# Decay differences of a state-space scan: rows broadcast by DMA against rows made by TensorE in PSUM

## The chip, the cores and the metric

One core of a Trainium2 chip runs the whole program. The metric is the device time of one execution in microseconds (us). Engines are called PE (TensorE), DVE (VectorE), ACT (ScalarE), POOL (GpSimd) and SP (SyncE); each runs its own instruction list in order, and they meet at semaphores only.

## The reference, cut to what matters

Two layers of a hybrid encoder over 256 tokens of 1024 features. A layer is differential attention beside a bidirectional Mamba-2 scan (SSD), then a mixture (PEER) in which each token gathers 128 rows of two tables.

```python
def segsum(a):
    cs = jnp.cumsum(a, axis=-1)
    diff = cs[..., :, None] - cs[..., None, :]
    ...
def ssd_scan(x, dt, a_neg, bm, cm):      # 32 heads, 8 groups of 4 heads, chunks of 128 tokens
    a_cs = jnp.cumsum(a, axis=-1)
    decay_in = jnp.exp(segsum(a))
    cb = jnp.einsum('bclgn,bcsgn->bgcls', cc, bc)
    y_diag = jnp.einsum('bgrcls,bcsgrp->bclgrp', cb[:, :, None] * decay_in, xs)
    ...
```

For every head the kernel thus needs a 128x128 matrix exp(F[l] - F[s]), where F is the running sum of a over a chunk of 128 tokens. F[s] differs by partition. F[l] runs along the free axis and must be the same on all 128 partitions: it is a row, broadcast over the partitions. There are 4 such tiles a group (t = 0 to 3: two directions by two chunks), each for 4 heads, so 128x512, and two cross-chunk tiles (t = 4, 5) which use the rows of t = 1 and t = 2 again.

## The kernel before, in words

All arithmetic is float32. The scan of a layer goes over 8 groups of 4 heads, and the order of work on each engine is written out by hand. Names used below, for group g:

- half(c, u): the first or second half of a weight chunk's projection, 16 matmuls 128x256 (L388). Ten halves (five chunks of z and of the gates) stand beside groups 0 to 4, two in each; the two halves of the first z chunk stand ahead of the groups.
- cb(g): c_times_b, two matmuls 128x256 (L512).
- y(g): 24 matmuls 128x64 (L544); it waits for m_ready(g).
- turn(g): four transposes of y (L554), after ACT has copied y out of PSUM (L753).
- differences (L1074, DVE): four tensor_scalar a tile (128x128) make F[l] - F[s], clipped at 0, in m_mat. block_exps (L760, ACT) takes exp in place, cross_exps (L772, ACT) makes t = 4 and 5 from the same rows, four activations a tile.
- decay_times_cb (DVE): two masks (L1081, L1082), four multiplications 128x512 (L1087), one 128x1024 (L1090), then m_ready(g).
- After the groups: L560 sums squares of y on PE (16 matmuls 128x256), L373 projects z.

PE's list for group g is: half(u=0), cb(g+1), y(g), half(u=1), turn(g). In groups 5 to 7 there are no halves. The rows F[l] come this way before: four small matmuls a layer put them in one bank (L477, L478), DVE copies it (L1037), POOL stores it to DRAM (L1311), and 16 transfers a layer of 512 KB read it back to all 128 partitions into three buffers fbuf (L1322). Parameters are read where they lie, in par_all.

One float32 matmul of the program leaves two records in the trace, so a count of x32 is 16 matmuls.

Of the kernel before, what the change touches and what calls it, by code (L numbers as in the profile page):

```python
# [21 lines left out]
P = 128  # L22
# [88 lines left out]
def encoder_kernel(nc, x, positions, consts, params, w_stream, w_dt, keys_t, norm2_rows, final_row,  # L111
                   peer_uv, out):
    with ExitStack() as ctx:
        rows_dram = nc.dram_tensor("cs_rows_dram", (DEPTH, 2 * SH, TB * P), F32, kind="Internal").ap()
        base = [(nc.sbuf_base + 63) // 64 * 64]
        end = nc.sbuf_usable_end

        def place(at, name, shape, dt=F32):

            size = int(np.prod(shape[1:])) * 4  # L120
            assert at + size <= end, (name, at + size, end)
            return nc.alloc_sbuf_tensor_at(name, shape, dt, offset=at), (at + size + 31) // 32 * 32

        def fixed(name, shape, dt=F32):
            t, base[0] = place(base[0], name, shape, dt)
            return t
# [7 lines left out]
        sin_t = fixed("sin_t", [P, SEQ])  # L134
        par_all = fixed("par_all", [P, DEPTH, NPAR])
        wdt_all = fixed("wdt_all", [P, DEPTH, KD * 2 * SH])
        ssq = fixed("ssq", [P, TB])
# [15 lines left out]

        def param_of(L):
            return lambda name, i=0, n=None: layer_param(L, name, i, n)

        def layer_param(L, name, i, n):
            a = PARAM[name][0] + i
            return par_all[:, L, a:(PARAM[name][1] if n is None else a + n)]

# [15 lines left out]
        cbm, at = place(at, "cbm", [P, 2, 6, P])  # L176
        fbuf, at = place(at, "fbuf", [P, 3, HPG, TB, P])
        y_grp, at = place(at, "y_grp", [P, 2, TB, HPG * SP_])
# [17 lines left out]

        o_view = fbuf[:, 0:2].rearrange("p n r b l -> p (n r b l)").rearrange("p (b h e) -> p b h e", b=TB, h=HEADS)
        cs_rows, _ = place(temps + 20480, "cs_rows", [P, TB, P])

# [32 lines left out]
        def once(name):  # L232
            return ctx.enter_context(nc.semaphore(name))
# [8 lines left out]
        trig_step = once("trig_step")  # L242
        trig_ready = once("trig_ready")
        x_ready = sem("x_ready", TB)
        alog_exp = sem("alog_exp", 1)
# [32 lines left out]
        xt_empty = sem("xt_empty", 8)  # L278
        rows_done = sem("rows_done", 1)
        rows_copied = sem("rows_copied", 1)  # L280
        rows_stored = sem("rows_stored", 16)
        f_loaded = [once(f"f_loaded{i}") for i in range(3)]
        cb_done = sem("cb_done", GROUPS)
# [32 lines left out]
        stored = once("stored")  # L316

        F_UNITS = 2 * GROUPS

        def unit(L, g, d):  # L320
            n = F_UNITS * L + 2 * g + d
            return n % 3, 16 * (n // 3 + 1)

# [21 lines left out]
        def _(pe):  # L345
# [5 lines left out]
            for L in range(DEPTH):  # L351
# [139 lines left out]
                for c in range(2):  # L491
                    chunk_wait(C_ATT + c)
                    wait(rows_copied, 1, L)
                    project(c % 2, lambda k: attT[:, k, :], 2 * c, mix_full)


                def turn_x(i):
# [6 lines left out]
                    ins.then_inc(xt_full.sem, 1)  # L504


                def c_times_b(g):
# [13 lines left out]
                for i in range(4, 8):  # L521
                    turn_x(i)
                half(C_Z, 1, M_Z + 1)
                wait(xt_empty, 8, L)
                c_times_b(0)
                beside = [C_Z + 1, C_Z + 2, C_Z + 3, C_GSSM, C_GSSM + 1]
                for g in range(GROUPS):
                    p = g % 2
                    if g < len(beside):
                        half(beside[g], 0, M_Z + 2 + 2 * g)  # L530
                    if g + 1 < GROUPS:
                        c_times_b(g + 1)
                    pe.wait_ge(m_ready.sem, m_ready.at(L, g + 1))
# [99 lines left out]
        def _(act):  # L633
# [11 lines left out]
            def gained(m0, gain, L):  # L645
                param = param_of(L)
# [14 lines left out]

            for L in range(DEPTH):
                param = param_of(L)
# [98 lines left out]
                def cross_exps(g, t):  # L762

                    d, b, col = (0, 1, HPG * g) if t == 4 else (1, 0, SH + HPG * g)
                    if g >= 2 and t == 4:
                        act.wait_ge(y_done.sem, y_done.at(L, g - 1))
                    slot, landed = unit(L, g, d)
                    act.wait_ge(f_loaded[slot], landed)
                    if g == 0:
                        wait(cums_copied, 1, L)  # L770
# [102 lines left out]
        def _(dve):  # L873
# [31 lines left out]

            for L in range(DEPTH):
                param = param_of(L)
                st = Steps(dve, dve_step, L)

# [14 lines left out]

                dve.wait_ge(x_ready.sem, x_ready.at(L, 1))
                lam4 = param("lam").rearrange("p (n c d) -> p n c d", n=2, c=2)
                step(dve.tensor_tensor(lamp[:], lam4[:, :, 0, :], lam4[:, :, 1, :], ALU.mult))
# [92 lines left out]
                for h in range(HEADS):  # L1020
# [43 lines left out]
                def differences(g, ts):  # L1064
                    p = g % 2
                    if g >= 2 and ts[0] == 0:
                        dve.wait_ge(y_done.sem, y_done.at(L, g - 1))
                    for t in ts:
                        d, b = divmod(t, 2)
                        slot, landed = unit(L, g, d)  # L1070
# [231 lines left out]
        def _(pool):  # L1302
# [5 lines left out]
            for L in range(DEPTH):  # L1308

                wait(rows_copied, 1, L)  # L1310
                pool.dma_start(rows_dram[L], cs_rows[0:2 * SH].rearrange("p b l -> p (b l)")).then_inc(rows_stored.sem, 16)  # L1311
                pool.wait_ge(rows_stored.sem, rows_stored.at(L, 16))
                wait(bank_full, M_ATT + 4, L)
                for n in range(F_UNITS):
                    g, d = divmod(n, 2)
                    if n >= 3:
                        gf, df = divmod(n - 3, 2)
                        pool.wait_ge(diff_ready.sem, diff_ready.at(L, 4 * gf + 2 * df + 2))
                        pool.wait_ge(offexp_done.sem, offexp_done.at(L, 2 * gf + df + 1))
                    row = d * SH + HPG * g  # L1320
                    slot, _ = unit(L, g, d)
# [108 lines left out]
```

## Time and profile before

| | |
|---|---|
| three runs | 2565.88, 2567.01, 2567.66 us (median 2567.01) |
| the profiled execution, its own time | 2567.66 us |
| its span | 2565.8 us |
| PE busy | 2153.8 us (84% of the span) |
| DVE, ACT, POOL busy | 1329.9, 768.5, 516.3 us |
| scan of layer 0, from the first y to the last square sum | 354.5 to 486.8 us |

The span is what the profile covers; the execution's own time is 1.86 us longer. A busy PE is not one at its peak, since ends of matmuls are modelled. The chain of work that ended last names at each moment what the end of the program hung on: where it runs through PE without a gap, more PE work is more time.

### The profile page before, as it was taken

The numbers are of one execution on the slowest core, as the hardware profiler recorded it, in microseconds if no ns is written. First come the engines' busy times: TensorE is split into PE (matmuls) and PEld (weight loads), VectorE is DVE, ScalarE is ACT, GpSimd is POOL, SyncE is SP. The second block draws the span as 40 slices with busy tenths as digits, with TensorE's granted clock in tenths as the row PEclk, the third lists the DMA queues.
The fourth block names the chain that finished last, engine by engine and source line by source line (L and its number), as shares of the span: only waits on it lengthen the run. The fifth ranks groups of instructions, "written<-read, shape, count | busy, mean of one in ns | idle before, by whom it ended". The sixth has DMA issues, their size and how long they took to land.

```text
span 2565.8 us, 22284 instructions
## 1 busy us (share of the span) xinstructions
PE 2153.8 (84%) x7864; PEld 1374.5 (54%) x7864; DVE 1329.9 (52%) x3223; ACT 768.5 (30%) x2043; POOL 516.3 (20%) x550
## 2 busy tenths in 40 slices
PE   5989999989877777777788999999897777777776
PEld 5678899858322222222275888988572223322322
DVE  1266354412776666765404772552146676667644
ACT  2034245301423333233211431651123323333232
POOL 0000000001533333333200000000024333333331
PEclk9999999899999999999999999999999999999999
DMA  4333443145999999999732334423359999999996
GB/s 155 117 111 131 173 154 148 75 154 220 406 422 421 421 421 421 422 421 421 326 131 98 132 132 157 165 107 118 137 215 422 421 421 421 421 421 422 421 421 272
DMA packets 90400, 705.27 MB, mean 275 GB/s; under 512 B 10000, under 2 KB 10128, under 8 KB 15792
## 3 DMA queue, kind: packets, MB, share of 16 engines
q0 software_dynamic: 78400, 553.81, 52.3%
q1 hardware_dynamic: 11168, 146.36, 15.1%
q10 hardware_dynamic: 720, 3.67, 0.4%
q8 instruction: 62, 1.02, 0.2%
q14 instruction: 50, 0.41, 0.0%
HBM read 702.62 MB, written 1.18 MB: 274 GB/s over the span
## 4 chain that ended last, share of the span: by engine, by line
PE 52%; DMA 33%; DVE 7%; ACT 4%; issue 2%; POOL 2%; ACTq 0%; SPq 0%; DVEq 0%; POOLq 0%
DMA ring<-in_peer_uv,ex_i 32%; PE bank L388 22%; PE bank L626 7%; PE bank L373 6%; DVE ring L1259 4%; PE bank L594 4%; PE bank L544 3%; PE bank L575 2%; PE bank L415 2%; POOL ring L1338 2%; ACT diag L856 1%; PE bank L560 1%; PE bank L436 1%; PE bank L608 1%; PE bank L460 1%
## 5 line engine op out<-in xcount | busy, mean ns | idle before, releaser
L626 PE MATMUL bank<-ring,diag 128*128 128x512 f32 x2048 | 956.9, 612 | 315.6 <-ACT diag L856 315.6
L626 PEld LDWEIGHTS bank<-ring,diag 128*128 128x128 f32 x2048 | 373.9, 192 | 898.2 <-ACT diag L856 520.5
L1259 DVE SCALAR_TENSOR_TENSOR ring<-ring,h 128x1024 f32<-128x1024 f32 x512 | 607.1, 1223 | 442.4 <-DMA ring<-in_peer_uv,ex_i 442.4
L1338 POOL DMA_INDIRECT ring<-in_peer_uv,ex_i x512 | 497.5, 972 | 1113.3 <-PE bank L626 658.0
L388 PE MATMUL bank<-hT,w_ring 128*128 128x256 f32 x2560 | 570.8, 383 | 1.9 <-ACT hT L651 1.9
L388 PEld LDWEIGHTS bank<-hT,w_ring 128*128 128x128 f32 x2560 | 486.3, 192 | 72.8 <-issue 5.3
L843 ACT ACTIVATE gel<-act_u 128x2 f32<-128x2 f32 x256 | 52.1, 203 | 856.4 <-DVE ring L1259 856.4
L856 ACT ACTIVATE diag<-cst,wgt 128x128 f32<-128x128 f32 x512 | 177.5, 394 | 8.3
L849 ACT ACTIVATE wgt<-gel,gate_w 128x1 f32<-128x1 f32 x512 | 123.0, 287 | 9.4
L1311 POOL DMA_DIRECT2D cs_rows_dram<-cs_rows x2 | 1.3, 663 | 605.0 <-DVE cs_rows L1037 605.0
L992 DVE SCALAR_TENSOR_TENSOR c_tmp<-xbc,par_all,c_tmp 128x254 f32<-128x254 f32 (+1 forms) x256 | 112.4, 480 | 4.6
L594 PE MATMUL bank<-hT,w_ring 128*128 128x256 f32 x512 | 112.0, 379 | 2.2 <-ACT hT L651 2.2
L373 PE MATMUL bank<-zT,w_ring 128*128 128x256 f32 x512 | 110.8, 379 | 0.0
L594 PEld LDWEIGHTS bank<-hT,w_ring 128*128 128x128 f32 x512 | 96.7, 190 | 15.5 <-ACT hT L651 2.7
L373 PEld LDWEIGHTS bank<-zT,w_ring 128*128 128x128 f32 x512 | 97.3, 190 | 13.2
L942 DVE TENSOR_TENSOR rot_tmp<-bank,sin_t 128x512 f32<-128x512 f32 x16 | 11.1, 692 | 144.9 <-PE bank L407 143.7
L1322 POOL DMA_DIRECT2D fbuf<-cs_rows_dram x32 | 17.3, 541 | 291.1 <-ACT m_mat L772 162.4
L544 PE MATMUL bank<-x_fwd,m_mat 128*128 128x64 f32 x384 | 70.6, 289 | 4.0 <-DVE m_mat L1090 4.0
L544 PE MATMUL bank<-x_bwd,m_mat 128*128 128x64 f32 x384 | 67.7, 287 | 0.0
L640 ACT ACTIVATE xn<-x_tok 128x1024 f32<-128x1024 f32 x10 | 10.5, 1048 | 181.2 <-DVE x_tok L1140 170.6
L990 DVE TENSOR_SCALAR c_tmp<-xbc,par_all 128x256 f32<-128x256 f32 x64 | 23.4, 408 | 77.5 <-ACT xbc L700 77.5
L544 PEld LDWEIGHTS bank<-x_fwd,m_mat 128*128 128x128 f32 x384 | 59.9, 206 | 5.6 <-DVE m_mat L1090 4.9
(188 smaller groups left out, 1717.6 us busy)
## 6 DMA issues: line engine op xcount, KB each, us to landing
w_ring<-in_w_stream SPq DMA_DIRECT2D x68, 2048.0 KB, 7.6
fbuf<-cs_rows_dram POOLq DMA_DIRECT2D x32, 512.0 KB, 5.7
ring<-in_peer_uv,ex_i POOLq DMA_INDIRECT x512
keys<-in_keys_t ACTq DMA_DIRECT2D x2, 1024.0 KB, 4.8
x_tok<-in_x SPq DMA_DIRECT2D x1, 1024.0 KB, 5.4
g2row<-in_norm_rows ACTq DMA_DIRECT2D x2, 512.0 KB, 5.6
out<-h SPq DMA_DIRECT2D x1, 1024.0 KB, 4.0
par_all<-in_params SPq DMA_DIRECT2D x1, 643.0 KB, 6.6
```

The costliest lines, as they stand in the source:

```text
L373: ins = pe.matmul(two(b0 + j // 2)[:, j % 2, :], w[:, k, j * P:(j + 1) * P], rhs(k), start=(k == 0), stop=(k == ks - 1))
L388: ins = pe.matmul(two(m % 2)[:, j % 2, :], w[:, k, j * P:(j + 1) * P], hT[:, k, :], start=(k == 0), stop=(k == KD - 1))
L415: ins = pe.matmul(bank[m % 2][:], hT[:, k, b * P:(b + 1) * P], w[:, k, :], start=(k == 0), stop=(k == KD - 1))
L544: ins = pe.matmul(bank[5 + p][:, col:col + SP_], m_mat[:, p, t, r, :], xs[:, s, h * SP_:(h + 1) * SP_], start=(n == 0), stop=(n == 2))
L594: ins = pe.matmul(two(i % 2)[:, j % 2, :], w[:, k, j * P:(j + 1) * P], hT[:, k, :], start=(k == 0), stop=(k == KD - 1))
L626: ins = pe.matmul(bank[b0 + n][:], diag[:, PAIR * (m % 2) + s, :], ring[:, slot, DM + n * 512:DM + (n + 1) * 512], start=False, stop=True, ...
L843: act.activation(gel[:, b, j:j + PAIR], act_u[:, b, j:j + PAIR], ACT.Gelu).then_inc(gelu_done.sem, 1)
L849: ins = act.activation(wgt[:, b, j + s:j + s + 1], gel[:, b, j + s:j + s + 1], ACT.Copy, scale=gates[:, j + s:j + s + 1])
L856: ins = act.activation(diag[:, PAIR * (m % 2) + s, :], ident, ACT.Copy, scale=wgt[:, b, j + s:j + s + 1])
L992: ins = dve.scalar_tensor_tensor(out=dst, in0=src, scalar=w, in1=dst, op0=ALU.mult, op1=ALU.add)
L1259: ins = dve.scalar_tensor_tensor(out=row, in0=row, scalar=1.0, in1=h2[:, b, :], op0=ALU.mult, op1=ALU.mult, accum_out=act_u[:, b, PAIR * k ...
L1338: pool.indirect_dma_start(ring[:, PAIR * q + s, :], None, peer_uv, bass.IndirectOffsetOnAxis(ap=ex_i[:, b, j:j + 1], axis=0))\
```

## The change

The rows no longer pass through DRAM. POOL multiplies a triangular matrix by the column of a, tile by tile, into a_tri (four tiles of 128x512, one set), and PE multiplies it by a matrix of ones ("decay"), which leaves the broadcast row in bank 2 or 3 of PSUM; DVE and ACT read it there. The 32 decay matmuls of a layer are put into PE's list: eight ahead of the first half of group 0, then for group g+1 two ahead of half(u=0) and two behind it. A decay waits for POOL's tile, and for the readers of the tile that had its bank two before. Beside this, each layer's parameters are first copied by DVE from par_all to par.

```diff
-        rows_dram = nc.dram_tensor("cs_rows_dram", (DEPTH, 2 * SH, TB * P), F32, kind="Internal").ap()
+        par = fixed("par", [P, NPAR])
-        fbuf, at = place(at, "fbuf", [P, 3, HPG, TB, P])
+        a_tri, at = place(at, "a_tri", [P, 4, HPG, P])
...
@@ PE
-                wait(bank_empty, M_GATT + 4, L)
-                for b in range(TB):
-                    pe.matmul(bank[0][0:SH, b * P:(b + 1) * P], a_v[:, b, 0:SH], tri_le, start=True, stop=True)
-                    ins = pe.matmul(bank[0][SH:2 * SH, b * P:(b + 1) * P], a_v[:, b, SH:2 * SH], tri_ge,
-                                    start=True, stop=True)
-                ins.then_inc(rows_done.sem, 1)
...
+                def decay(g, t):
+                    wait(atri_ready, 4 * g + t + 1, L)
+                    if 4 * g + t >= 2:
+                        wait(diff_ready, 4 * g + t - 1, L)
+                    if t == 3:
+                        wait(offexp_done, 2 * g + 1, L)
+                    if t == 0 and g > 0:
+                        wait(offexp_done, 2 * g, L)
+                    pe.matmul(bank[2 + t % 2][:], ones, a_tri[:, t, :, :], start=True, stop=True)\
+                        .then_inc(f_done.sem, 1)
...
                 half(C_Z, 1, M_Z + 1)
+                decay(0, 0)
+                decay(0, 1)
+                decay(0, 2)
+                decay(0, 3)
                 wait(xt_empty, 8, L)
                 c_times_b(0)
                 for g in range(GROUPS):
+                    if g + 1 < GROUPS:
+                        decay(g + 1, 0)
+                        decay(g + 1, 1)
                     if g < len(beside):
                         half(beside[g], 0, M_Z + 2 + 2 * g)
                     if g + 1 < GROUPS:
+                        decay(g + 1, 2)
+                        decay(g + 1, 3)
                         c_times_b(g + 1)
@@ ACT, cross_exps(g, t)
-                    d, b, col = (0, 1, HPG * g) if t == 4 else (1, 0, SH + HPG * g)
+                    src, col = (1, HPG * g) if t == 4 else (2, SH + HPG * g)
-                    slot, landed = unit(L, g, d)
-                    act.wait_ge(f_loaded[slot], landed)
+                    wait(diff_ready, 4 * g + src + 1, L)
                     for r in range(HPG):
-                        ins = act.activation(m_mat[:, g % 2, t, r, :], fbuf[:, slot, r, b, :], ACT.Exp,
+                        ins = act.activation(m_mat[:, g % 2, t, r, :], bank[2 + src % 2][:, r * P:(r + 1) * P], ACT.Exp,
@@ DVE
+                dve.tensor_copy(par[:], par_all[:, L, :])\
+                    .then_inc(par_ready.sem, 1)
+                wait(par_ready, 1, L)
-                wait(rows_done, 1, L)
-                dve.tensor_copy(cs_rows[0:2 * SH].rearrange("p b l -> p (b l)"), bank[0][0:2 * SH, 0:TB * P])\
-                    .then_inc(rows_copied.sem, 1)
@@ DVE, differences(g, ts)
-                        dve.wait_ge(f_loaded[slot], landed)
+                        wait(f_done, 4 * g + t + 1, L)
-                            ins = dve.tensor_scalar(m_mat[:, p, t, r, :], fbuf[:, slot, r, b, :],
+                            ins = dve.tensor_scalar(m_mat[:, p, t, r, :], bank[2 + t % 2][:, r * P:(r + 1) * P],
@@ POOL
-                for n in range(F_UNITS):
...
-                    pool.dma_start(fbuf[:, slot].rearrange("p r b l -> p (r b l)"),
-                                   rows_dram[L:L + 1, row:row + HPG, :].rearrange("o r t -> o (r t)")
-                                   .broadcast_to([P, HPG * TB * P])).then_inc(f_loaded[slot], 16)
+                for g in range(GROUPS):
+                    for t in range(4):
+                        d, b = divmod(t, 2)
+                        if g >= 1:
+                            wait(f_done, 4 * (g - 1) + t + 1, L)
+                        pool.tensor_tensor(a_tri[:, t], bc(tri_ge if d else tri_le, 1, HPG),
+                                           bc(a_v[:, b, d * SH + HPG * g:d * SH + HPG * (g + 1)], 2, P), ALU.mult)\
+                            .then_inc(atri_ready.sem, 1)
```

## Rows read from the trace of the kernel before

**Rows 1.** The page's chain that ended last: shares by engine, then by line

```profile
PE 52%; DMA 33%; DVE 7%; ACT 4%; issue 2%; POOL 2%; ACTq 0%; SPq 0%; DVEq 0%; POOLq 0%
DMA ring<-in_peer_uv,ex_i 32%; PE bank L388 22%; PE bank L626 7%; PE bank L373 6%; DVE ring L1259 4%; PE bank L594 4%; PE bank L544 3%; PE bank L575 2%; PE bank L415 2%; POOL ring L1338 2%; ACT diag L856 1%; PE bank L560 1%; PE bank L436 1%
```

**Rows 2.** The chain in order of time: start us, length us, what, records

```profile
87.65 3.43 PE bank L407 x8
...
354.50 5.40 PE bank L544 x48
...
375.07 5.30 PE bank L544 x48
...
436.50 5.30 PE bank L544 x48
...
466.45 9.28 PE bank L544 x48
477.52 9.31 PE bank L560 x32
486.82 55.27 PE bank L373 x256
...
1729.44 9.33 PE bank L544 x48
```

**Rows 3.** Who waited for whom, PE alone, 328 to 487 us

```profile
PE bank L554 <- ACT y_grp L753: 2.3, 3, 0.9
PE bank L544 <- DVE m_mat L1090: 2.0, 1, 2.0
```

**Rows 4.** The page's DMA issues: KB each, median us from issue to landing

```profile
w_ring<-in_w_stream SPq DMA_DIRECT2D x68, 2048.0 KB, 7.6
fbuf<-cs_rows_dram POOLq DMA_DIRECT2D x32, 512.0 KB, 5.7
```

**Rows 5.** Timeline 295 to 350 us: start, length, instruction [idle before]

```profile
296.93 0.30 PE L477 MATMUL bank<-cst,a_v 128*32 128x128 f32 x1
...
297.49 1.97 PE L487 MATMUL bank<-cst,fbuf 128*128 128x128 f32 x16
...
329.20 0.68 DVE L1056 TENSOR_TENSOR x_fwd<-bank,dt_v 128x512 f32<-128x512 f32 x1
...
342.48 3.21 DVE L1074 TENSOR_SCALAR m_mat<-fbuf,f_col 128x128 f32<-128x128 f32 x16
...
345.70 1.03 PE L512 MATMUL bank<-xbc 128*128 128x256 f32 x4
...
347.81 1.28 ACT L772 ACTIVATE m_mat<-fbuf,off_b 128x128 f32<-128x128 f32 x4
348.99 1.14 ACT L760 ACTIVATE m_mat<-m_mat 128x512 f32<-128x512 f32 x2
```

**Rows 6.** Timeline from 450 us: DVE and ACT at the scan's end

```profile
450.14 0.69 DVE L1102 TENSOR_TENSOR zT<-zT,xbc 128x512 f32<-128x512 f32 x1
...
455.65 0.58 ACT L753 ACTIVATE y_grp<-bank 128x512 f32<-128x512 f32 x1
...
487.77 1.75 DVE L1127 RECIPROCAL r_bc<-r_bc 128x256 f32<-128x256 f32 x1 [0.48 <-ACT r_bc L809]
```

**Rows 7.** Timeline of DVE where layer 1 starts

```profile
1285.40 0.17 DVE L917 TENSOR_SCALAR rms<-ssq 128x2 f32<-128x2 f32 x1 [1.35 <-ACT xn L640]
...
1287.05 1.42 DVE L921 TENSOR_SCALAR xn<-x_tok,rstd 128x1024 f32<-128x1024 f32 x2
```

**Rows 8.** Windows: us, busy of PE, PEld, DVE, ACT, POOL, PE's granted clock, DMA

```profile
416.00:436.00 20.00, 20.00 (x120) 18.25 (x119) 9.18 (x26) 11.83 (x22) 1.07 (x2) 1.00 0.41 151
...
449.00:457.00 8.00, 7.09 (x60) 6.83 (x59) 7.09 (x18) 7.97 (x20) 0.54 (x1) 1.00 0.16 67
...
464.00:466.50 2.50, 0.50 (x5) 0.26 (x3) 2.50 (x5) 0.00 (x0) 0.00 (x0) 1.00 0.00 0
466.50:471.00 4.50, 4.50 (x27) 4.50 (x28) 1.37 (x3) 0.00 (x0) 0.00 (x0) 0.65 0.00 0
...
480.00:487.00 7.00, 7.00 (x29) 5.38 (x28) 4.07 (x15) 4.43 (x6) 0.00 (x0) 0.89 0.01 2
```

More of the change, by code:

```diff
@@ L152, in const, with param @@
             return cst[:, CONST[name][0]:CONST[name][1]]
-        def param_of(L):
-            return lambda name, i=0, n=None: layer_param(L, name, i, n)
-        def layer_param(L, name, i, n):
+        def param(name, i=0, n=None):
             a = PARAM[name][0] + i
-            return par_all[:, L, a:(PARAM[name][1] if n is None else a + n)]
+            return par[:, a:(PARAM[name][1] if n is None else a + n)]
         ident, tri_le, tri_ge, ones = const("ident"), const("tri_le"), const("tri_ge"), const("ones")
@@ L195, in encoder_kernel @@
         pos_i, _ = place(temps + 8192, "pos_i", [P, SEQ], I32)
-        o_view = fbuf[:, 0:2].rearrange("p n r b l -> p (n r b l)").rearrange("p (b h e) -> p b h e", b=TB, h=HEADS)
-        cs_rows, _ = place(temps + 20480, "cs_rows", [P, TB, P])
+        o_view = a_tri[:].rearrange("p t r l -> p (t r l)").rearrange("p (b h e) -> p b h e", b=TB, h=HEADS)
         at = arena
@@ L243, in encoder_kernel @@
         trig_ready = once("trig_ready")
+        par_ready = sem("par_ready", 1)
         x_ready = sem("x_ready", TB)
@@ L278, in encoder_kernel @@
         xt_empty = sem("xt_empty", 8)
[L279 to L282, printed above, removed]
+        atri_ready = sem("atri_ready", 4 * GROUPS)
+        f_done = sem("f_done", 4 * GROUPS)
         cb_done = sem("cb_done", GROUPS)
@@ L316, in encoder_kernel @@
         stored = once("stored")
[L318 to L322, printed above, removed]
         block = ctx.enter_context(nc.Block())
@@ L492, in _ @@
                     chunk_wait(C_ATT + c)
-                    wait(rows_copied, 1, L)
                     project(c % 2, lambda k: attT[:, k, :], 2 * c, mix_full)
@@ L645, in gained @@
             def gained(m0, gain, L):
-                param = param_of(L)
                 for j in range(4):
@@ L662, in _ @@
             for L in range(DEPTH):
-                param = param_of(L)
                 act.wait_ge(x_ready.sem, x_ready.at(L, 1))
                 squares(0, L)
+                wait(par_ready, 1, L)
                 act.activation(aneg[:], param("alog"), ACT.Exp).then_inc(alog_exp.sem, 1)
@@ L762, in cross_exps @@
                 def cross_exps(g, t):
-                    d, b, col = (0, 1, HPG * g) if t == 4 else (1, 0, SH + HPG * g)
+                    src, col = (1, HPG * g) if t == 4 else (2, SH + HPG * g)
                     if g >= 2 and t == 4:
                         act.wait_ge(y_done.sem, y_done.at(L, g - 1))
-                    slot, landed = unit(L, g, d)
-                    act.wait_ge(f_loaded[slot], landed)
-                    if g == 0:
-                        wait(cums_copied, 1, L)
+                    wait(diff_ready, 4 * g + src + 1, L)
                     for r in range(HPG):
-                        ins = act.activation(m_mat[:, g % 2, t, r, :], fbuf[:, slot, r, b, :], ACT.Exp,
+                        ins = act.activation(m_mat[:, g % 2, t, r, :], bank[2 + src % 2][:, r * P:(r + 1) * P], ACT.Exp,
                                              bias=off_b[:, col + r:col + r + 1])
@@ L906, in _ @@
             for L in range(DEPTH):
-                param = param_of(L)
                 st = Steps(dve, dve_step, L)
@@ L925, in _ @@
                 dve.wait_ge(x_ready.sem, x_ready.at(L, 1))
+                dve.tensor_copy(par[:], par_all[:, L, :])\
+                    .then_inc(par_ready.sem, 1)
+                wait(par_ready, 1, L)
                 lam4 = param("lam").rearrange("p (n c d) -> p n c d", n=2, c=2)
@@ L1308, in _ @@
             for L in range(DEPTH):
-                wait(rows_copied, 1, L)
-                pool.dma_start(rows_dram[L], cs_rows[0:2 * SH].rearrange("p b l -> p (b l)")).then_inc(rows_stored.sem, 16)
-                pool.wait_ge(rows_stored.sem, rows_stored.at(L, 16))
+                wait(a_ready, 1, L)
                 wait(bank_full, M_ATT + 4, L)
-                for n in range(F_UNITS):
[L1315 to L1321, printed above, removed]
-                    pool.dma_start(fbuf[:, slot].rearrange("p r b l -> p (r b l)"),
-                                   rows_dram[L:L + 1, row:row + HPG, :].rearrange("o r t -> o (r t)")
-                                   .broadcast_to([P, HPG * TB * P])).then_inc(f_loaded[slot], 16)
+                for g in range(GROUPS):
[6 more added lines that the diff above has]
+                            .then_inc(atri_ready.sem, 1)
                 for p in range(TB * PARTS):
```

1 line of the change is left out of this document (removed).

## The prediction, made before the change was run

> **What bounds the kernel now.** I began with the page's chain of work that ended last, its shares by engine and line [rows 1]. The gathers of the mixture (DMA) and PE carry it; none of its large lines is one that the change removes (L1322, L1074, L772), so what was taken away did not set the end. What is added is PE work, so the question is whether PE is the chain where it is added. The chain in order of time says so [rows 2]: y(1) starts at 375.07 and y(4) at 436.50, three groups in 61.4 us, 20.48 us a group. PE's own work in a group is two halves, y, cb and turn. A 128x256 matmul takes 55.27 / 128 = 0.432 us (L373, 256 records are 128 matmuls), so the halves (32) are 13.8 us, cb (2) 0.86, y 5.30, turn about 0.4: 20.4 us. That leaves nothing to wait in. The windows agree: PE is busy 20.00 of 20.00 us, DVE 9.18 and ACT 11.83 [rows 8]. The list of waits closes the case: from 328 to 487 us PE waited 4.3 us in all, every time in groups 5 to 7 or behind them [rows 3]. No wait on a transfer is among them; a weight chunk lands in 7.6 us [rows 4] and has 20.48 us to do so.
>
> Groups 5 to 7 are another regime, without halves: latencies between the engines show, and there the clock falls. From 464.0 to 466.5 PE is busy 0.50 of 2.50 us (it waits 2.0 us for L1090), and the clock granted next is 0.65, a mix of full and half, back to 0.89 only in 480 to 487 [rows 8]. So y(7) takes 9.28 us where the others take 5.30, and L560 9.31 [rows 2]. Layer 1 repeats it (y(7) 9.33 us), so each sum is made for one layer and doubled.
>
> **The change part by part.**
>
> *Decay matmuls.* 32 a layer, 128x512, float32. The nearest row is L407, the same shape, four matmuls back to back in 3.43 us: 0.857 us each, and twice the 128x256 price, 0.864, says the same [rows 2]. So 27.4 us of PE work a layer, on an engine that is the chain.
>
> *Groups 0 to 4, in the steady part.* From y(0) to y(4) there are four intervals with four decays each: 4 x 3.43 = 13.7 us. I looked for new stalls and find none: decays 2 and 3 of a group stand behind a half of 6.9 us, in which DVE needs two tiles of differences and ACT one of cross-exps; decays 0 and 1 wait for readers that ran in the group before. DVE and ACT have 11 and 8 us to spare of 20 [rows 8], and now 23.9 us for the same work.
>
> *The start.* Before, y(0) begins 8.8 us after PE leaves the second half (345.70 to 354.50), filled with cb, half, cb [rows 5, 2]. Now eight decays stand in this path: 6.86 us. Four also wait for their readers, since there are two banks. Four differences take 3.21 / 4 = 0.8 us, 0.9 with their end; four cross-exps 1.28; two block-exps 1.14 [rows 5]. Decay (0,2) needs the differences of tile 0 while only decay (0,1) runs: stall 0.3. Decay (0,3) needs those of tile 1 and then cross-exps of ACT: 0.9 + 1.3, less the 0.86 of decay (0,2), plus handing over: 1.4. Decay (1,0) needs cross-exps of t = 5, which ACT does behind two block-exps: 1.1 + 1.3, less decay (0,3) and cb (1.7): 0.6. Sum 6.9 + 2.3 = 9.1 us.
>
> *The end, y(4) to y(7).* Before, 441.80 (436.50 + 5.30) to 466.45: 24.65 us, of which 3.6 us are idle (2.0 for L1090, the rest for y copies) [rows 2, 3]. So 21.05 us are work. Add eight decays (6.9). The halves that hid the readers are gone, so in group 6 and group 7 decay 2 stalls 0.3 and decay 3 1.35, as at the start: 3.3. Two y copies stay (0.58 [rows 6] and handing over, 0.7 each): 1.4. The 2.0 us for L1090 goes, since m_ready(7) comes about 6 us after cb(7) (masks, four multiplications, one large), and y(6) with its turn fills that: PE is now later than DVE. Sum 32.6, that is +8.0 us.
>
> *The clock at the end.* With the 2.0 us gap gone, the longest idle stretch between y(4) and y(7) is 1.35 us, and decays and cb stream directly behind it. From 449 to 457 us, with 0.9 us idle, the clock stayed 1.00 [rows 8]. I take it that it stays full: y(7) 5.30 for 9.28, L560 16 x 0.432 = 6.9 and 0.3 of handing over for 9.31, the turn 0.3 shorter: -6.3 us. The other bound is 0.
> The Trainium skill, "TensorE: Matmul & The Clock Gate" (Part 1 and its table of rules), says that idle gaps between matmul bursts throttle the clock back; by it the y(7) gap is the cause, as the row shows, and new gaps of the decays could be one too, which is the rival below.
>
> *What is removed.* L477/L478 take 297.49 - 296.93 = 0.55 us of PE ahead of L487 [rows 5]: -0.55. The copy L1037, the store and the 16 broadcasts lie beside PE's work: 0, since nothing waited for them on PE [rows 3]. If that cover were not there, a broadcast would be 5.7 us [rows 4].
>
> *Reads from PSUM.* DVE reads 128x512 from PSUM in 0.68 us [rows 5] and multiplies SBUF tiles of that shape in 0.69 [rows 6]; the price of L1074 and L772 I leave as it is. Between 0 and 0.1 us more for each of four instructions would add at most 0.4 to each stall at start and end, seven of them: 0 to 3 us.
>
> *POOL's products.* 32 a layer, 128x512; the trace has no arithmetic of POOL. From below: DVE's multiplication of this shape, 0.69 us. From above, the slowest row for each element: L1127, 1.75 us for 256 columns, so 3.5 for 512 [rows 6]. PE's need is four in 23.9 us, or 6 us each. In the start, decay (1,1) comes some 7 us after decay (0,0) freed its tile, and two products must fit: up to 3.3 us each is hidden, at 3.5 it costs 0.7. I take 0. They share the time with DVE, though, which is the third rival.
> The Trainium skill, "GPSIMD Engine Reference" (section 3, measured numbers), has 4497 ns for an addition of 2048 float32 columns, so an estimate of 1.1 us here; by it the sum is the same.
>
> *The copy to par.* 643 columns; 1024 take 0.7 us [rows 7], so 0.45, at most 0.8. DVE then idles 1.35 us for ACT's squares [rows 7] and the copy lies in that: 0.
>
> Sum for a layer: -0.55 + 9.1 + 13.7 + 8.0 - 6.3 = 23.95 us; for two 47.9. Against the profiled execution's 2567.66 this is 2615.6; the median is 0.65 lower, so 2614.9.
>
> **The rivals.**
>
> *The clock falls at the end all the same* (in y(7) or in L560). For: 0.3 + 1.35 us idle around one decay is nearly the old 2.0 us gap, and y matmuls leave PE thinly used. Against: full streaming on both sides of it. Then 6.3 us a layer do not come back: 2627.5. A fall in L560 alone would cost half of that.
>
> *Decays are hidden, not slower.* Mechanism: the scan is paced by something else than PE, such as the weight stream, and decays fill PE's waits. It decides once 24 of the 27.4 us a layer are hidden; with all hidden the sum is -3.5 a layer: 2560. For: only the page's warning that busy PE is modelled. Against: a period equal to the sum of PE's work, and no wait on a transfer.
>
> *POOL and DVE get in each other's way.* POOL's products for group 7 run from decay (6,0) on, just where DVE's masks and multiplications of group 6 stand. If each of POOL's four holds DVE up by its own length at 1 to 3 us, DVE is late for the differences of group 7 by up to 4 to 5 us, past the slack; groups 0 to 4 have slack enough. At the upper price it is 5 us a layer: 2625.
> The Trainium skill, "SBUF — State Buffer" (engine ports), says that a DVE instruction with two SBUF inputs and a GpSimd one that reads SBUF lock each other out for a whole instruction; no row here shows it, as POOL only issues transfers in this trace.
>
> **How the numbers follow.** Forecast (27.4 of matmuls on the path, clock full): 0.57. Clock falls: 0.28. POOL against DVE, alone or with a fall: 0.11. Hidden: 0.04. The predicted time is 2615. The range reaches below to where most stalls at start and end (5.6 us a layer) do not show, 2606, and above to a fallen clock with PSUM reads at the dear bound, 2631. Within 0.2% (5 us, what this kernel's runs can tell from nothing) would need the hidden case at nearly its full size: faster 0.02, same 0.02, slower 0.96.
>
> **What would show it.** 64 decay matmuls at 0.86 us apiece in PE's rows; y(1) to y(4) 23.9 us apart; y(0) about 18 us after the second half; y(7) at 5.3 us with the clock 1.00 in front of L560; PE waits on L1074 and L772 of 5 to 6 us a layer, none on POOL; L921 of layer 1 as late after the last x_tok copy as now. Wrong would be: a period still near 20.5 us, PE waiting for a_tri, a decay matmul of another length, or a clock under 1.00 in y(7).

## The result, and the profile after

The changed kernel takes 2627.99 us in the median (2626.55 to 2631.36, four runs) against 2566.45 before (2565.60 to 2567.66): a ratio of 1.0242, 95% interval 1.0224 to 1.0260. That is 61.5 us slower, where 48 were forecast. The profiled execution took 2626.18 us with a span of 2624.3, which is 58.5 us more than the span before.

The chain by line; the decay matmul is L497, the halves L377, y L546 [rows 1 before]:

```profile
DMA ring<-in_peer_uv,ex_i 31%; PE bank L377 21%; PE bank L628 7%; PE bank L362 6%; PE bank L596 4%; DVE ring L1255 4%; PE bank L546 3%; PE bank L577 2%; PE bank L404 2%; PE bank L497 2%; POOL ring L1330 2%; ACT diag L854 1%; PE bank L425 1%
```

The chain in order of time through the scan of layer 0 [rows 2 before]: start, length, what, records.

```profile
297.84 27.89 PE bank L362 x128
...
343.04 0.87 PE bank L497 x2
343.94 1.14 DVE m_mat L1070 x4
...
361.05 5.30 PE bank L546 x48
...
456.69 5.30 PE bank L546 x48
...
472.60 1.28 ACT L770
473.89 1.15 ACT m_mat L770 x4
475.18 1.23 PE bank L497 x2
476.41 1.71 PE bank L505 x4
478.12 6.00 PE bank L546 x48
...
498.57 5.32 PE bank L546 x48
...
505.22 7.59 PE bank L562 x32
512.81 55.27 PE bank L362 x256
```

The start of the first decay, the end of the second half, is 342.88 in the timeline, as 345.70 was read from the timeline before; the other points are rows of the chain. Held against the rows of before, layer 0 reads so:

| stretch | before | after | change | forecast |
|---|---|---|---|---|
| second half to y(0) | 8.80 | 18.17 | +9.4 | +9.1 |
| y(0) to y(4) | 82.00 | 95.64 | +13.6 | +13.7 |
| y(4) to y(7) | 29.95 | 41.88 | +11.9 | +8.0 |
| y(7) to the projection of z | 20.37 | 14.24 | -6.1 | -6.3 |

A measure used below is the whole scan stage, from the start of the attention projection (first L373 before, first L362 after) to that of the z projection: 186.16 us before (300.66 to 486.82), 214.97 after (297.84 to 512.81), so +28.8 a layer. Layer 1 has the same +28.8 (1591.45 to 1806.41 after). Ahead of it, 0.7 us a layer are saved (L477/L478).

The list of waits of PE, 300 to 540 us of the changed kernel [rows 3 before]: in total, times, longest.

```profile
PE bank L497 <- ACT m_mat L770: 3.6, 2, 2.5
PE bank L556 <- ACT y_grp L754: 2.1, 3, 0.7
PE bank L497 <- DVE m_mat L1070: 1.5, 3, 0.5
PE bank L497 <- POOL a_tri L1313: 1.1, 1, 1.1
```

The last row is to be read with care. It is the wait in front of decay (0,3), which the code lets wait for cross-exps of ACT too. POOL's tile for the next group happened to end at the same moment. The seventh experiment shows whose it is.

Windows of the changed kernel [rows 8 before]:

```profile
468.00:478.00 10.00, 7.03 (x22) 3.87 (x21) 6.16 (x19) 6.23 (x15) 4.12 (x4) 0.90 0.01 2
478.00:486.00 8.00, 7.31 (x55) 6.85 (x54) 4.39 (x7) 1.22 (x3) 0.00 (x0) 0.91 0.00 0
...
498.00:503.00 5.00, 5.00 (x46) 5.00 (x47) 1.57 (x3) 0.00 (x0) 0.00 (x0) 1.00 0.01 3
```

The granted clock is 1.00 in y(7), as forecast. It dips ahead of y(5), which was not forecast: behind a 2.45 us gap of PE in front of decay (6,3), cb takes 1.71 us for 0.86 and y(5) 6.00 for 5.32.

### The profile page after: what moved, and what is told of

Its sections match the earlier page's. It is cut to its first block, busy times and chain, and to the rows that moved or that the text cites. A ratio compares the mean times of both kernels' runs of the same rounds, so it can differ in the third digit from the quotient of the medians.

```text
span 2624.3 us, 22565 instructions
## 1 busy us (share of the span) xinstructions
PE 2202.4 (84%) x7976; PEld 1388.8 (53%) x7976; DVE 1349.7 (51%) x3223; ACT 764.7 (29%) x2043; POOL 563.6 (21%) x580
## 4 chain that ended last, share of the span: by engine, by line
PE 54%; DMA 32%; DVE 7%; ACT 4%; issue 2%; POOL 2%; ACTq 0%; SPq 0%; DVEq 0%; POOLq 0%
DMA ring<-in_peer_uv,ex_i 31%; PE bank L377 21%; PE bank L628 7%; PE bank L362 6%; PE bank L596 4%; DVE ring L1255 4%; PE bank L546 3%; PE bank L577 2%; PE bank L404 2%; PE bank L497 2%; POOL ring L1330 2%; ACT diag L854 1%; PE bank L425 1%; PE bank L505 1%; PE bank L562 1%
## 5 line engine op out<-in xcount | busy, mean ns | idle before, releaser
L377 PE MATMUL bank<-hT,w_ring 128*128 128x256 f32 x2560 | 569.1, 382 | 1.9 <-ACT hT L652 1.9
L377 PEld LDWEIGHTS bank<-hT,w_ring 128*128 128x128 f32 x2560 | 485.7, 191 | 77.0 <-issue 10.1
L1313 POOL TENSOR_TENSOR a_tri<-cst,a_v 128x512 f32<-128x512 f32 x64 | 66.7, 1062 | 899.0 <-PE bank L470 604.3
L1070 DVE TENSOR_SCALAR m_mat<-bank,f_col 128x128 f32<-128x128 f32 x256 | 69.5, 342 | 148.6 <-PE bank L497 148.6
L992 DVE SCALAR_TENSOR_TENSOR c_tmp<-xbc,par,c_tmp 128x254 f32<-128x254 f32 (+1 forms) x256 | 112.3, 480 | 4.6
L362 PE MATMUL bank<-zT,w_ring 128*128 128x256 f32 x512 | 110.8, 379 | 0.0
L362 PEld LDWEIGHTS bank<-zT,w_ring 128*128 128x128 f32 x512 | 97.3, 190 | 13.2
L497 PE MATMUL bank<-a_tri,cst 128*128 128x512 f32 x128 | 62.7, 604 | 12.7 <-ACT m_mat L770 7.2
L546 PE MATMUL bank<-x_fwd,m_mat 128*128 128x64 f32 x384 | 66.3, 275 | 0.0
L546 PE MATMUL bank<-x_bwd,m_mat 128*128 128x64 f32 x384 | 64.7, 278 | 0.0
L990 DVE TENSOR_SCALAR c_tmp<-xbc,par 128x256 f32<-128x256 f32 x64 | 23.4, 408 | 77.7 <-ACT xbc L701 77.7
## 6 DMA issues: line engine op xcount, KB each, us to landing
ring<-in_peer_uv,ex_i POOLq DMA_INDIRECT x512, 19.4
```

The lines of the kernel that those rows point to most:

```text
L362: ins = pe.matmul(two(b0 + j // 2)[:, j % 2, :], w[:, k, j * P:(j + 1) * P], rhs(k), start=(k == 0), stop=(k == ks - 1))
L377: ins = pe.matmul(two(m % 2)[:, j % 2, :], w[:, k, j * P:(j + 1) * P], hT[:, k, :], start=(k == 0), stop=(k == KD - 1))
L497: pe.matmul(bank[2 + t % 2][:], ones, a_tri[:, t, :, :], start=True, stop=True)\
L546: ins = pe.matmul(bank[5 + p][:, col:col + SP_], m_mat[:, p, t, r, :], xs[:, s, h * SP_:(h + 1) * SP_], start=(n == 0), stop=(n == 2))
L992: ins = dve.scalar_tensor_tensor(out=dst, in0=src, scalar=w, in1=dst, op0=ALU.mult, op1=ALU.add)
L1070: ins = dve.tensor_scalar(m_mat[:, p, t, r, :], bank[2 + t % 2][:, r * P:(r + 1) * P], f_col[:, b, col:col + 1], 0.0, ALU.subtract, ALU.min)
```

## The experiments

"Scan" is the length of the scan stage in layer 0's trace; "time" the median. The kernel before, run beside them on the same chip, stood at 2566.74 (first four), 2567.49 (x5 to x9) and 2569.26 (x10).

| kernel | scan us | time us | ratio, 95% interval |
|---|---|---|---|
| before | 186.16 | 2566.5 | |
| changed | 214.97 | 2628.0 | 1.0242 (1.0224 to 1.0260) |
| x1 matmuls alone | 205.18 | 2607.0 | 1.0153 (1.0136 to 1.0170) |
| x2 table early | 212.04 | 2621.6 | 1.0214 (1.0197 to 1.0231) |
| x3 four banks | 213.97 | 2622.3 | 1.0212 (1.0195 to 1.0229) |
| x4 before, gap filled | 180.33 | 2560.0 | 0.9970 (0.9960 to 0.9980) |
| x5 no copy to par | 214.97 | 2628.0 | 1.0239 (1.0222 to 1.0256) |
| x6 narrow decays | 218.67 | 2634.3 | 1.0263 (1.0246 to 1.0281) |
| x7 narrow products | 214.85 | 2628.8 | 1.0236 (1.0218 to 1.0253) |
| x8 four banks, filled | 208.10 | 2614.1 | 1.0180 (1.0163 to 1.0197) |
| x9 before, all filled | 181.41 | 2550.6 | 0.9933 (0.9920 to 0.9947) |
| x10 four banks, all filled | 208.10 | 2604.9 | 1.0136 (1.0119 to 1.0152) |

### x1: the matmuls without their waits

```diff
 # the kernel before, PE only; at each place of a decay in the change:
+    pe.matmul(bank[2 + t % 2][:], ones, cst[:, 0:512], start=True, stop=True)
```

> The kernel before, plus the 32 decay matmuls of a layer at the places where the change puts them, on constant data, without any wait and read by nobody; rows still come by DMA. If the price of a decay matmul (0.87 us) on PE's chain carries the loss: the start gets 8 x 0.87 = 6.9 us longer, y(0) to y(4) 13.7, and at the end 6.9 fill the 2.0 us gap and keep the clock, so 6.9 - 2.0 - 6.1 = -1.2; 19.4 a layer, 2566.5 + 39 = 2605. The rest of the change's 61 us would be handing over. If instead PE waits for something else in the steady part (rival: decays hidden), under 2580. If the two-bank waits and not the matmuls make the loss (rival), it stays near 2567.

Measured: 2607.0 us; scan +19.0 a layer against 19.4 expected. Of its chain:

```profile
346.84 3.43 PE bank L508 x8
...
362.34 5.30 PE bank L554 x48
...
457.97 5.30 PE bank L554 x48
...
492.57 5.32 PE bank L554 x48
```

y(0) to y(4) takes 95.63 us, exactly the change's 95.64: in the steady part the loss is the matmuls and nothing else. y(4) to y(7) takes 34.60 us, 7.3 less than in the change, and the start 15.5 (346.84 to 362.34), 2.7 less. These 10 us a layer are the handing over: decays that wait for the readers of their bank, with the table load and the dip of the clock that the next experiment takes away. The clock stays full through y(7).

### x2: ACT's table load ahead of the wait

```diff
 # the changed kernel, ACT, behind the last gate of group 4
+                    if g == 4:
+                        act.activation(warm[:], ones[:, 0:1], ACT.Exp)
```

> The changed kernel plus one exp of a single column on ACT right behind the last sigmoid of group 4, so that the exp table is loaded ahead of the wait for the differences of group 6. If the 2.45 us gap of PE in front of decay (6,3) is 1.28 us of table load and the rest as in group 7 (1.17), and if that gap is what pulls the clock down in the cb and y(5) behind it (6.00 and 1.71 us for 5.32 and 0.86), it saves 1.3 + 1.5 = 2.8 us a layer: 2622. Rival: the clock falls there from thin work anyway, then only 1.3 a layer: 2625.

Measured: 2621.6 us, scan 2.93 us shorter (2.8 expected). The gap in front of decay (6,3) fell from 2.45 to 1.17 us, and the clock is 1.00 over the whole of group 6. First ACT's row in the changed kernel, then ACT's and PE's in x2 (both timelines), then the window of x2:

```profile
472.60 1.28 ACT L770 ACT_TABLE_LOAD   x1 [2.77 <-DVE m_mat L1070]
```

```profile
470.10 1.28 ACT L803 ACT_TABLE_LOAD   x1
...
474.15 1.10 PE L498 MATMUL bank<-a_tri,cst 128*128 128x512 f32 x2 [1.17 <-POOL a_tri L1316]
```

```profile
466.00:482.00 16.00, 13.72 (x79) 10.49 (x77) 10.37 (x26) 7.51 (x18) 4.12 (x4) 1.00 0.01 2
```

The load of the exp table stands behind the wait for the differences, so all of its 1.28 us is on the chain; the bracket says that ACT idled 2.77 us before it. One dummy exp ahead of the wait takes it off. Of 2.9 us, 1.3 are the load and the rest is the clock that no longer dips. The name POOL behind the 1.17 us is again one to distrust: the code holds decay (6,3) back for ACT's cross-exps, and PE's wait in the same place of group 7 has the same 1.17 us with ACT's name in the changed kernel.

### x3: four banks at the end

```diff
 # the changed kernel, rows of groups 6 and 7
-    bank[2 + t % 2]
+    bank[(2, 3, 0, 1)[t]]      # and the waits of decay(g, t) for the readers of that bank
```

> The changed kernel with four banks for the rows of groups 6 and 7 (two more are free once the projections are over), so that the four decays of a group need not wait for readers of the same group. If the waits on the two banks cost what the trace shows (0.52 + 2.45 + 0.53 + 1.17 us) and the clock dip 1.5, PE gains 6.2 us a layer, of which y(7) may give 0.5 back to DVE: 2628 - 11.5 = 2616. Rival: the latency chain of DVE and ACT simply ends later instead (m_ready late in y(6) and y(7)), then 2624 to 2628.

Measured: 2622.3 us where 2616 was expected, scan only 1.0 us shorter. The rows show why. The waits between decays did go, and y(4) to y(7) shrank by 7.1 us: here the half behind y(4) starts at 464.17 and y(7) at 493.61, 29.44 us, where the change has 36.58 (461.99 to 498.57). But y(7) and the square sums run at half clock again. Chain, then windows:

```profile
464.17 6.96 PE bank L380 x32
...
493.61 9.12 PE bank L562 x48
...
504.52 9.47 PE bank L578 x32
```

```profile
492.00:494.00 2.00, 1.17 (x10) 0.81 (x8) 2.00 (x4) 0.60 (x1) 0.00 (x0) 1.00 0.00 0
494.00:499.00 5.00, 5.00 (x31) 5.00 (x31) 1.07 (x2) 0.00 (x0) 0.00 (x0) 0.62 0.01 3
```

What the four banks give (7.1), the clock takes (6.1). The clock fell here behind y(6), a 0.69 us wait, the turn and 0.1 to 0.3 us more, so a gap of 2 us is not needed. My reading of the kernel before, that the 2.0 us gap alone brings the clock down, is too simple. Nor is it clear what spared the changed kernel and x1: they have the same y(6), the same 0.69 us wait and the same turn, and only the 0.1 to 0.3 us and the spacing of the decays ahead of y(6) differ. Layer 1 repeats the fall (y(7) 9.06 us).

### x4: the gap of the kernel before filled

```diff
 # the kernel before, PE, in group 7 ahead of the wait for m_ready
+                    else:
+                        for t in range(2):
+                            pe.matmul(bank[2 + t][:], ones, cst[:, 0:512], start=True, stop=True)
```

> The kernel before plus two matmuls 128x512 on constant data in front of PE's wait for m_ready(7), read by nobody: they fill 1.7 of the 2.0 us gap. If that gap is what halves the clock through y(7) and the square sums, y(7) takes 5.3 us and L560 about 7.5: 6.1 us less a layer, 2566.5 - 12 = 2554. Rival: the clock falls because the y matmuls use PE thinly, whatever the gap: then it stays at 2566.

Measured: 2560.0 us where 2554 was expected. The scan is 5.83 us shorter in each layer, for 6.1 expected; the total gives only 6.7 of the 12. The rows of y(7) and the square sums, and the projection behind the second norm:

```profile
465.51 5.59 PE bank L547 x48
...
472.42 7.60 PE bank L563 x32
...
575.28 23.23 PE bank L597 x96
```

Before, that last line (L594) takes 20.96 us; now 23.23, and 22.99 in layer 1. It takes 23.17 in the changed kernel too, 22.92 in x2 and 22.6 in x1, and 20.96 in x3, where the clock had fallen in y(7). It looks as if a fall in y(7) kept this projection at full speed, but x6 below is a counterexample: its clock is at half through y(5), y(6) and y(7), and the projection still takes 23.00 and 22.95 us. PE idles some 6 us for the second norm ahead of it in all of them, and the clock falls there in the kernel before as well (0.65 from 577 to 582 us). What differs is where it comes back: by the start of the projection before, some 4 us into it in the changed kernel:

```profile
601.00:608.00 7.00, 3.67 (x16) 3.27 (x16) 4.04 (x5) 3.79 (x11) 0.00 (x0) 0.59 0.36 151
608.00:612.00 4.00, 3.94 (x9) 3.19 (x10) 0.00 (x0) 0.00 (x0) 0.00 (x0) 0.50 0.46 123
```

So in x4 2.1 us a layer of what the scan gains are given back 90 us later. Whether the two are coupled at all these runs do not show.

### x5: the copy to par undone

```diff
-                dve.tensor_copy(par[:], par_all[:, L, :])\
-                    .then_inc(par_ready.sem, 1)
-                wait(par_ready, 1, L)
```

> The changed kernel with the parameters read from par_all again, no copy to par. If the copy lies in DVE's 1.35 us wait for ACT's squares, nothing changes: 2628, and the scan takes the same 215.0 us (start of the attention projection to start of the z projection). Rival: the copy delays the norm at the start of layer 1 by its own 0.5 us and more: up to 1 us less, which only the trace can show.

Measured: 2628.0 us, scan 214.97. The copy costs nothing.

### x6: decays of 16 columns

```diff
 # the changed kernel, decay(g, t)
+                    n = 512 if g == 0 else 16
-                    pe.matmul(bank[2 + t % 2][:], ones, a_tri[:, t, :, :], start=True, stop=True)\
+                    pe.matmul(bank[2 + t % 2][:, 0:n], ones, a_tri[:, t].rearrange("p r l -> p (r l)")[:, 0:n],
+                              start=True, stop=True)\
```

> The changed kernel with 16 columns for 512 in each decay matmul from group 1 on: every wait and every semaphore stays, and the rest of the row is left as it was (so the decay factors of groups 1 to 7 are not computed). If the matmul's length carries the steady part, y(1) to y(4) go back to about 20.7 us apart; there and at the start 16 + 4 times 0.8 us are saved, in groups 6 and 7 about half of it, since the readers stay on the path: 19 us a layer with the clock kept, 2590; with the clock falling in y(7) as it did before the change 2598. Rival: the waits carry the loss, then above 2615.

From group 1 on this kernel makes only the first 16 columns of each row, so its results are not the right ones; its time is what counts here. Measured: 2634.3 us, slower than the change, where 2590 to 2598 was expected. The expectation missed. Chain, waits of PE (320 to 540 us), windows:

```profile
381.82 5.30 PE bank L548 x48
...
403.19 5.30 PE bank L548 x48
...
451.23 6.96 PE bank L377 x32
...
466.16 10.15 PE bank L548 x48
...
496.40 10.15 PE bank L548 x48
...
516.94 3.24 PE bank L362 x15
```

```profile
PE bank L498 <- DVE m_mat L1072: 5.7, 4, 3.2
```

```profile
462.00:480.00 18.00, 14.67 (x64) 14.07 (x64) 8.63 (x22) 5.61 (x15) 1.04 (x1) 0.52 0.01 1
480.00:520.00 40.00, 36.94 (x159) 33.66 (x159) 18.92 (x46) 12.37 (x25) 0.00 (x0) 0.62 0.05 12
```

In the steady part the expected thing happens: y's are 21.37 us apart (381.82 to 403.19) instead of 23.91, a gain of 10.2 us over four intervals. But once the halves are over, PE has only waits, cb and y's matmuls of 64 columns, and the clock falls to half from about 462 us until the square sums. y(5), y(6) and y(7) take 10.15 us each, and the end (y(4)'s end to the z projection) grows from 50.8 to 65.7. This could be read as the full decay matmuls having held the clock up as dense work, but the run does not show it by itself: with short decays PE also waits longer. The fall sets in during a wait of 3.18 us in front of decay (6,3), with one of 1.16 us just ahead of it, where the change has 2.45 and 0.52. What the run does show is that the clock then stays at half through three y's whose waits are 1.7 us at most.

### x7: products of 16 columns

```diff
 # the changed kernel, POOL: 4 columns of each of the four heads
+                        n = P if g == 0 else 4
-                        pool.tensor_tensor(a_tri[:, t], bc(tri_ge if d else tri_le, 1, HPG),
+                        pool.tensor_tensor(a_tri[:, t, :, 0:n], bc((tri_ge if d else tri_le)[:, 0:n], 1, HPG),
```

> The changed kernel with 16 columns for 512 in POOL's products from group 1 on (so the rows of groups 1 to 7 are not computed rightly). The list of waits names POOL for 1.1 us in front of decay (0,3), and DVE's multiplications of group 0 take 4.18 us for four instead of 2.50 while POOL multiplies. If POOL is off PE's path, and the 1.1 us is ACT's, the scan stays at 215.0 us within 0.3 and the time at 2628. Rival: POOL's hold on DVE costs the chain, then 1 to 5 us less a layer: 2618 to 2626.

Here too the rows of groups 1 to 7 are left unfinished. Measured: 2628.8 us, scan 214.85: POOL is off the path. The timeline of x7 around decay (0,3), then the multiplications of DVE in x7 and in the changed kernel:

```profile
350.77 1.10 PE L497 MATMUL bank<-a_tri,cst 128*128 128x512 f32 x2 [1.11 <-ACT m_mat L770]
...
353.73 2.53 DVE L1083 TENSOR_TENSOR m_mat<-m_mat,cbm 128x512 f32<-128x512 f32 x4
```

```profile
350.38 4.18 DVE L1083 TENSOR_TENSOR m_mat<-m_mat,cbm 128x512 f32<-128x512 f32 x4
...
350.67 2.75 POOL L1313 TENSOR_TENSOR a_tri<-cst,a_v 128x512 f32<-128x512 f32 x2 [1.03 <-PE bank L497]
```

The same 1.11 us wait is there although POOL's products for the next group now take 0.22 us each, and it bears ACT's name: it always was ACT's. And the hold between POOL and DVE is real: 4.18 us beside POOL's products, 2.53 without, and POOL's two take 2.75 instead of 2.04. It falls where DVE has slack, beside the multiplications of group 0; from group 2 to group 5 four of them take 2.50 us in the changed kernel.

### x8: four banks, and one filler behind y(6)

```diff
 # x3, PE, ahead of the wait for ACT's copy of y
+                    if g == 6:
+                        pe.matmul(bank[6][:], ones, cst[:, 0:512], start=True, stop=True)
```

> The four-bank variant of the changed kernel plus one matmul 128x512 on constant data behind y(6), read by nobody, in the 0.7 us in which PE waits for ACT's copy. In the four-bank run the clock fell to 0.5 in y(7) (9.1 us) though PE had idled no longer than 0.7 us. If dense work behind y(6) keeps the clock, y(7) and the square sums give 6.1 us a layer back and the later projection takes 2.2 back again (20.96 to 23.2): 2622.3 - 7.8 = 2614.5. Rival: the clock falls all the same: 2622.5.

Measured: 2614.1 us (2614.5 expected), scan 208.10. The row of y(7), which was 9.12 in x3:

```profile
493.66 5.58 PE bank L562 x48
```

One dense matmul of 0.86 us, in a wait of 0.7, is worth 5.9 us in the scan of each layer (213.97 to 208.10) through the clock.

### x9: the kernel before with every long wait of PE filled

```diff
 # x4, and in PE's list:
+                if L > 0:
+                    fill(7, 3)        # seven matmuls 128x512 into bank 3
                 turn_normed(0)
...
                 scores(0)
+                fill(9, 4)
...
+                fill(6, 5)
                 turn_normed(1)
```

> The kernel before with matmuls 128x512 on constant data, read by nobody, at four places where PE waits: two in front of y(7) as in the fourth experiment, nine behind the first scores of attention (PE idles 9 us there), six ahead of the second norm's transposes (6.0 us idle), seven ahead of those of layer 1 (6.8 us idle). Each set is shorter than the wait that it fills. Clock kept through y(7): 5.8 us a layer; no slow stretch in the projection behind it, and the transposes of the second norm 1.5 us shorter; 2.2 a layer in the first half of attention; 3 us at the start of layer 1: 2566.5 - 22 = 2544. Rival: each stretch that is kept at full clock is paid for by a fall elsewhere, as 2.2 us were in the fourth experiment: 2555 to 2560.

Measured: 2550.6 us, 17 us faster than the kernel before, and the fastest version of all (22 were expected). The clock is 1.00 in the windows that were slow (122 to 135 us had 0.80 before, 570 to 580 had 0.68), and the projection behind the second norm and the first one of layer 1 (57.55 before) are at full speed:

```profile
122.00:135.00 13.00, 11.55 (x48) 6.23 (x47) 8.00 (x26) 2.56 (x10) 0.00 (x0) 1.00 0.00 0
```

```profile
572.60 20.96 PE bank L605 x96
...
1283.17 55.52 PE bank L392 x256
```

The clock is not full everywhere in this kernel, and the place is telling. The scan of layer 0 takes 181.41 us, that of layer 1 180.33. In layer 0 the clock dips ahead of y(6), in a stretch to which the fillers add nothing, behind a y copy that PE waits 0.92 us for: the turn takes 1.12 us for 0.66 and cb 1.71 for 0.86. Chain, then the window:

```profile
453.52 1.71 PE bank L519 x4
455.22 5.64 PE bank L554 x48
```

```profile
445.00:457.00 12.00, 11.08 (x78) 10.48 (x77) 10.95 (x32) 10.92 (x27) 0.54 (x1) 0.86 0.13 46
```

The same matmuls with the same waits run at full clock in layer 1 of this kernel and in both layers of x4 and of the kernel before. So what PE does in the stretch itself does not decide alone where the clock falls. Another sign: the first projection of layer 0, which no edit touches, takes 55.52 us in some of the traces and 57.2 to 57.9 in others.

### x10: four banks, with every long wait filled

The edit is x8's with the three further sets of fillers of x9.

> The four-bank variant with its one filler behind y(6), and the three other sets of fillers of the ninth experiment (behind the first scores, ahead of both norms' transposes). With PE's clock full everywhere the distance to the ninth kernel (2550.6 us) is what the change costs by itself. From the filled four-bank run: the projection behind the second norm 2.1 us a layer less, the transposes 1.5, the first half of attention 2.2, the start of layer 1 2.5: 2614.1 - 14 = 2600, that is 49.5 above the ninth kernel. Of this 2 x 27.4 = 55 are the decay matmuls, less the gap in front of y(7), plus the handing over at the start. Rival: the fillers' gain does not add to the four banks' and it stays above 2608.

Measured: 2604.9 us, 5 more than expected, and 54.3 above x9. In its trace the projection behind the second norm takes 22.65 us in layer 0, in spite of the filler, and 20.96 in layer 1, so the clock was not full everywhere. In layer 1, where both run at full clock, the scan takes 208.09 us (1578.84 to 1786.93) against 180.33 (1549.73 to 1730.06) in x9: 27.8 us. That is 32 decay matmuls at 0.857, 27.4 us, and next to nothing else: with four banks the handing over at the end is gone, and what remains at the start is repaid by the wait for m_ready that disappears. Twice 27.8 is 55.5, less 0.7 a layer saved ahead of the scan: 54.1. That it meets the 54.3 so closely is in part luck, since layer 0 differs on both sides: there the scans are 26.7 us apart, because x9 has its dip, and the projection behind the second norm is 1.7 us longer in x10.

## Why the prediction was right or wrong, point by point

- *PE is the chain, and decays lie on it in groups 0 to 4.* Right: +13.6 for 13.7 a layer. x1 repeats the figure without any wait, x6 takes most of it away. A decay matmul takes 0.86 us, as L407's row said.
- *The start.* Right: 9.4 for 9.1. The stalls came out as 0.45, 1.11 and, at decay (1,0), 0.35 beyond the work, instead of 0.3, 1.4 and 0.6. They are 0.4 less in sum, and the rest of the 9.4 is what the sum left out: a decay that stands behind a wait takes 1.10 us, not 0.86 (0.5 for the two), and 0.1 at decay (1,2).
- *The end, y(4) to y(7).* Wrong in size: +11.9 for +8.0, the term that failed. I put decay 2 and decay 3 of groups 6 and 7 at 0.3 and 1.35 us of stall. Group 7 has 0.53 and 1.17. Group 6 has 0.52 and 2.45, since ACT's load of the exp table (1.28) stands behind the wait, on the chain; the sum has no term for it, although the trace of before has the load too (1.28 us at 449.66, on the chain ahead of cross-exps). Behind that gap came a short fall of the clock, another 1.6 (0.85 in cb, 0.68 in y(5), 0.1 in the decay). Both are shown by x2, 2.9 us a layer. The remaining 1 us is four decays that stand behind a wait and take 1.10 us, not 0.86. x1 and x2 are 4.3 us apart in this stretch (34.60 and 38.94), of which the four waits are 3.4.
- *The clock through y(7).* It stayed full and gave 6.1 of 6.3 us. The outcome is right; the cause that the step names, the 2.0 us gap, does not hold as a condition. In x3 the clock fell with 0.7 us and a little more of idleness, and in x6 it fell for the whole end. Putting a dense matmul or two ahead of y(7) or of the turn before it kept it through y(7) each time that it was tried (x4, x8, x9, x10). Thin decays lost it, but with a longer wait of 3.18 us (x6). And x9 shows the same stretch of matmuls and waits with a dip in one layer and without in the other. So where the clock falls is not settled by the length of a gap, nor by the stretch alone; what else enters stays open. The page's rule of idle gaps, which the prediction named as the cause (the Trainium skill, "TensorE: Matmul & The Clock Gate", Part 1), agrees with x4 and does not account for x3, where no wait of this stretch was over 0.7 us; the measurement decides.
- *What the step on the clock left out.* The projection behind the second norm became 2.2 us a layer slower (20.96 to 23.17). The sum has no term for a clock that comes back later elsewhere. The two profiled executions differ by 58.5 us, and the rows add up to it: twice 28.8, less 1.4 ahead of the scans, plus 4.5 in this projection, less 2.1 in the first projection of layer 0 (57.65 before, 55.52 here). The medians differ by 61.5; the other 3 us are in no trace. Of the 13.6 between forecast (47.9) and measurement, the end's 3.9 a layer and this projection are 12.
- *POOL's products hidden, PSUM reads nearly free, the copy free.* Right for the time. POOL takes 1.04 us each in the median and up to 1.48 beside DVE's multiplications, between the bounds of 0.69 and 3.5. Four differences from PSUM take 1.13 us for the 0.9 that I counted, inside the 0.4 a stall that I allowed. x5: 0.
- *The rivals.* The decays were not hidden. POOL and DVE do hold each other up, by 1.65 us in one place, without a price (x7). The clock rival came true in another form and place than I gave it: a dip of 1.6 us ahead of y(5), not a fall in y(7) of 6.3. Its number, 2627.5, is nevertheless the one that was measured (2628.0), and that is chance: y(7) takes 5.32 us at full clock, and the time went into the end and the projection. The total alone would have picked the wrong rival.

The Trainium skill, "GPSIMD Engine Reference" (section 3, measured numbers), gave an estimate of 1.1 us for POOL's product; the trace has 1.04. The Trainium skill, "SBUF — State Buffer" (engine ports), says that a DVE instruction with two SBUF inputs and a GpSimd one that reads SBUF block each other; the trace agrees in that both become longer, DVE's four multiplications 4.18 us beside POOL and 2.53 without, POOL's two products 2.75 and 2.04. That one waits for a whole instruction of the other these rows do not show.

## What to carry to other kernels

Where the period of a stage equals the sum of one engine's work, work put on that engine is paid in full, and a transfer taken off in return pays nothing: here 55 us of matmuls bought away 34 small and large transfers that nobody waited for. Price the two regimes of a stage apart: in the steady part count durations, in the latency-bound tail follow each semaphore, table loads of ACT that stand behind a wait included. And price the clock as part of the schedule: one dense matmul in a wait of 0.7 us was worth 5.9 us, and filling all of PE's long waits with idle work made the kernel before 0.7% faster. These runs give no rule for where the clock falls, so such a filler has to be tried and its rows read, in each layer.

## What the runs showed of the hardware that was not expected

- TensorE's granted clock fell to half with no idle stretch over 0.7 us (x3), behind and within y's matmuls of 64 columns, each with a weight load of its own; a PE that the windows show as busy 5.00 of 5.00 us can be at 0.62.
- Taking work away made the kernel slower: decays of 16 columns instead of 512 cost 6.3 us in the total, because y(5) to y(7) went from 6.0, 5.3 and 5.3 to 10.15 us each; PE's longest wait grew with it, from 2.45 to 3.18 us.
- A clock kept in y(7) came with 1.6 to 2.3 us more in another stretch 90 us later, in both layers and in each of the kernels that kept it without filling the wait for the second norm; x9 filled it and had 20.96 us there in both layers, x10 only in layer 1. The reverse does not hold: x6 lost the clock in y(7) and had 23.00 us there as well.
- The same matmuls with the same waits ran at full clock in five stretches (both layers of the kernel before and of x4, layer 1 of x9) and with a dip of 1.1 us in the sixth (layer 0 of x9).
- A wait on several semaphores can bear the wrong name: POOL's for 1.11 us that stayed when POOL's work was cut to a fifth.
